# Per-slice modulation vectors, reordered first loads and a lagged first norm

**Profiler page.** The page is one execution under the profiler, slowest core; times in us unless marked ns, Lnnn a source line. Parts: engine busy times, 40 slices in busy tenths (PEclk is TensorE's granted clock), DMA queues, the critical chain, the costliest instruction groups (busy, mean ns, idle before and its releaser), DMA issues.

```text
span 2780.7 us, 45770 instructions
## 1 busy us (share of the span) xinstructions
PE 2687.7 (97%) x15906; PEld 2309.6 (83%) x15906; DVE 1986.5 (71%) x2871; ACT 1456.6 (52%) x2187; POOL 122.1 (4%) x72
## 2 busy tenths in 40 slices
PE   5999899998999989999999999999999999999999
PEld 3866678885999867788899987999877888899987
DVE  7854689996898566653699947899555753699954
ACT  3353478885555246753555525555336753455532
POOL 1432111100000000000000000000000000000000
PEclk9999799998999999999999999999999999999999
DMA  7731499993332331123233232332333113323222
GB/s 285 276 136 38 169 349 409 405 374 122 103 105 83 102 144 61 53 76 114 91 107 106 91 108 89 99 100 89 101 103 115 60 62 112 108 92 106 91 97 100
DMA packets 95245, 377.57 MB, mean 136 GB/s; under 512 B 10833, under 2 KB 11105, under 8 KB 92897
## 3 DMA queue, kind: packets, MB, share of 16 engines
q1 hardware_dynamic: 89072, 348.69, 35.7%
q0 software_dynamic: 4608, 16.78, 1.5%
q10 hardware_dynamic: 1456, 10.66, 1.0%
HBM read 363.50 MB, written 16.78 MB: 137 GB/s over the span
## 4 chain that ended last, share of the span: by engine, by line
PE 85%; DVE 6%; issue 5%; ACT 3%; DMA 0%; POOL 0%; SPq 0%; ACTq 0%; POOLq 0%; DVEq 0%
PE pb L1404 16%; PE pb L1406 15%; PE pb L1405 15%; PE pb L1789 10%; PE pb L1791 10%; PE pb L1790 10%; PE pb L1973 1%; PE pb L2005 1%; PE pb L1929 1%; PE pb L1478 1%; ACT SP L1286 1%; DVE hid L2689 1%; PE pb L1657 1%; PE pb L1982 1%; DVE SP L2841 0%
## 5 line engine op out<-in xcount | busy, mean ns | idle before, releaser
L1789 PE MATMUL pb<-bl,g_wh 128*128 128x256 f32 x2464 | 701.9, 285 | 9.7 <-DVE bl L2600 5.7
L1790 PE MATMUL pb<-bh,g_wl 128*128 128x256 f32 x2464 | 697.9, 283 | 0.0
L1791 PE MATMUL pb<-bh,g_wh 128*128 128x256 f32 x2464 | 697.8, 283 | 0.0
L1789 PEld LDWEIGHTS pb<-bl,g_wh 128*128 128x128 f32 x2464 | 473.4, 192 | 14.3 <-issue 8.2
L1790 PEld LDWEIGHTS pb<-bh,g_wl 128*128 128x128 f32 x2464 | 473.5, 192 | 1.6 <-issue 1.4
L1791 PEld LDWEIGHTS pb<-bh,g_wh 128*128 128x128 f32 x2464 | 473.6, 192 | 0.0
L2639 DVE TENSOR_TENSOR w_lo<-raw,w_hi 128x1024 fp32r<-128x1024 f32 x164 | 200.3, 1223 | 201.9 <-ACT w_hi L679 201.1
L1404 PE MATMUL pb<-hl,w_hi 128*128 128x512 f32 (+1 forms) x728 | 304.1, 418 | 20.5 <-DVE hl L2133 9.8
L679 ACT ACTIVATE w_hi<-raw 128x1024 fp32r<-128x1024 f32 x194 | 204.2, 1057 | 190.8 <-PE pb L1406 176.7
L1405 PE MATMUL pb<-hh,w_lo 128*128 128x512 f32 (+1 forms) x728 | 287.1, 394 | 0.0
L1406 PE MATMUL pb<-hh,w_hi 128*128 128x512 f32 (+1 forms) x728 | 286.9, 394 | 0.0
(11 more groups left out here) (450 smaller groups left out, 5355.6 us busy)
## 6 DMA issues: line engine op xcount, KB each, us to landing
raw<-in_wstream SPq DMA_DIRECT2D x220, 512.0 KB, 3.3
m_raw<-in_moe_stream SPq DMA_DIRECT2D x96, 512.0 KB, 6.1
g_own<-in_gu_stream SPq DMA_DIRECT2D x44, 768.0 KB, 4.2
raw<-in_gu_stream SPq DMA_DIRECT2D x44, 768.0 KB, 4.2
m_first<-in_moe_stream SPq DMA_DIRECT2D x48, 512.0 KB, 6.0
hf<-in_moe_stream SPq DMA_DIRECT2D x48, 512.0 KB, 5.2
ada_ring<-in_ada SPq DMA_DIRECT2D x8, 2048.0 KB, 8.1
g_own<-in_gu_stream SPq DMA_DIRECT2D x44, 256.0 KB, 3.1
```

Source lines behind the costliest of these rows:

```text
L1789: pe.matmul(o, lh, rl, start=first and k == 0, stop=False, skip_group_check=True)
L1790: pe.matmul(o, ll, rh, start=False, stop=False, skip_group_check=True)
L1791: m = pe.matmul(o, lh, rh, start=False, stop=k == 3, skip_group_check=True)
```

**Timings so far.**

| | us |
|---|---|
| median of 3 runs | 2786.39 |
| range of the 3 runs | 2783.6 to 2788.97 |
| the profiled execution's own time | 2782.57 |
| its span in the profile | 2780.7 |
| TensorE busy with matmuls | 2687.7 (97%) |
| VectorE busy | 1986.5 (71%) |
| ScalarE busy | 1456.6 (52%) |
| GpSimd busy | 122.1 (4%) |
| TensorE from 0 to 40 us, busy | 9.26 |

**Reference program.**

```python
def first_block(x, c, w_ada, b_ada, g_mix, w_in, ...):
    c_act = jax.nn.silu(c)
    for l in range(DEPTH):                      # DEPTH = 1
        mod = (c_act @ w_ada[l] + b_ada[l])[:, None, :]
        sh1, sc1, gt1, sh2, sc2, gt2 = jnp.split(mod, 6, axis=-1)
        h = rms_norm(x, g_mix[l]) * (1.0 + sc1) + sh1
        x = x + gt1 * token_mix(h, w_in[l], ...)      # z = h @ w_in
        ...
```

**Patch.** Five things change together. The columns of `w_ada` are laid out in pairs, the scale and the shift of one slice side by side, and are loaded in eight pieces of 1 MB with a semaphore each. The input `x` is loaded in two halves directly behind the first piece; the first weights come behind the fourth piece. VectorE makes gain and shift of a slice as soon as its two columns are summed, and starts the norm of slice k behind the sums of slice k + 4. ScalarE does the squares and the root before the high part of the first weights. TensorE waits until three slices are normed, runs four matmuls whose result is not used, and then both first tiles, with a lag of 4 instead of 5.

```diff
--- before.py
+++ after.py
@@ -148,7 +148,8 @@
 X_L = 2 * KD
 
 N_EXP, M_SLOTS, M_RAW, M_AHEAD = 12, 6, 12, 8
-M_BASE = (0,) * 6 + (80, 80, 16, 16, 16, 48)
+AHEAD = 4
+M_BASE = (16,) * 5 + (0, 80, 80, 16, 16, 16, 48)
 N_MOE = NE * N_EXP
 B_G, B_U, B_H, B_Y, B_T = 1, 2, 3, (4, 5), (6, 7)
 B_TOK = ((2, 3, 4, 5), (6, 7, 0, 2))
@@ -321,6 +322,8 @@
 
         def by_group(ap):
             return ap.rearrange("p t (g e) -> p t g e", g=NG)
+
+        gain_from = small[:, 328:328 + KD]
 
         v_cols = [stemp[:], htmp[:, 0, :], htmp[:, 1, :]]
 
@@ -442,6 +445,7 @@
         hf_ready, lg_tok, tok_ready, tab_mm, tab_ready, h_rows_out, y_zero = (sem(n) for n in (
             "hf_ready", "lg_tok", "tok_ready", "tab_mm", "tab_ready", "h_rows_out", "y_zero"))
         m_in = [sem(f"m_in{s}") for s in range(M_SLOTS)] + in_or_slot
+        first_in, x_half = m_in[0:4] + ada_in, m_in[4]
 
         m_hid, m_lod, m_used = (sem(n) for n in ("m_hid", "m_lod", "m_used"))
         (rows_in, rows_mm, gh_ready, gl_ready, m_silu, m_hidf, hidT_mm, hidT_hi, hidT_lo, y_ready, y_out, pair_add, comb_mm, x_moe,
@@ -472,17 +476,19 @@
         def _(sp):
             sp.dma_start(crow[:], bass.AP(cond.tensor, 0, [[0, P], [1, D]])).then_inc(x_in, 16)
 
-            def load_first_ada(d):
-
-                cols = slice(ADA_EACH * d, ADA_EACH * (d + 1))
-                sp.dma_start(adaw[:, cols, :], ada[:, cols, :]).then_inc(ada_in[d], 16)
+            def load_first_ada(k):
+
+                sp.dma_start(adaw[:, 2 * k:2 * k + 2, :], ada[:, 2 * k:2 * k + 2, :]).then_inc(first_in[k], 16)
 
             load_first_ada(0)
+            sp.dma_start(x[:, 0:4, :], xT[:, 0:4, :]).then_inc(x_half, 16)
+            sp.dma_start(x[:, 4:KD, :], xT[:, 4:KD, :]).then_inc(vec_in, 16)
+            for k in range(1, 4):
+                load_first_ada(k)
             for s in range(2):
                 sp.dma_start(raw[s][:], wstream[s]).then_inc(w_raw[s], 16)
-            sp.dma_start(x[:], xT).then_inc(vec_in, 16)
-            for d in range(1, ADA1 // ADA_EACH):
-                load_first_ada(d)
+            for k in range(4, KD):
+                load_first_ada(k)
 
             def stream_pair(j, g_done=None):
                 for s in range(2):
@@ -502,7 +508,7 @@
                              ada[:, bass.ds(ADA1 + ADA_EACH * d, ADA_EACH), :]).then_inc(ada_in[u], 16)
 
             stream_pair(1)
-            sp.wait_ge(mod_ready, 1)
+            sp.wait_ge(mod_ready, 3 * KD)
             for u in range(2):
                 load_ada(u, u)
             with sp.Fori(1, (ADA - ADA1) // ADA_EACH // 2) as i:
@@ -637,7 +643,7 @@
             lows(1, j0)
             low(j0, 0)
             pool.wait_ge(con_in, 16)
-            pool.wait_ge(vec_in, 48)
+            pool.wait_ge(x_in, 32)
             pool.wait_ge(ada_used, (ADA - ADA1) // ADA_EACH)
             low(j0, 1)
             for i, (j, s) in enumerate(((j0 + 1, 0), (j0 + 1, 1), (j0 + 2, 0))):
@@ -664,9 +670,9 @@
 
         @block.scalar
         def _(act):
-            act.dma_start(vec[:], vecs).then_inc(vec_in, 16)
+            act.dma_start(vec[:], vecs).then_inc(x_in, 16)
+            act.dma_start(con[:], const).then_inc(con_in, 16)
             act.dma_start(lvec_all[:], lvecs.rearrange("l p n -> p l n")).then_inc(vec_in, 16)
-            act.dma_start(con[:], const).then_inc(con_in, 16)
             for started in (*z_evac, m_silu, vT_ready):
                 act.sem_inc(started, 1)
             step = Tally(act, astep)
@@ -714,22 +720,24 @@
                         act.activation(hh[:, k, :], htmp[:, k % 2, :], ACT.Identity,
                                        bias=shift(k)).then_inc(h_hi, 1)
 
-            act.wait_ge(x_in, 16)
+            act.wait_ge(x_in, 32)
             act.activation(crow[:], crow[:], ACT.Silu).then_inc(c_act, 1)
-            for s in range(2):
-                hi(0, s, used=False)
-            act.wait_ge(vec_in, 48)
 
             step(act.activation(small[:, 8:8 + NR], V("lam", 0, NR), ACT.Abs))
             act.activation(small[:, 12:12 + NR], small[:, 8:8 + NR], ACT.Exp, scale=-1.0).then_inc(c_act, 1)
             act.preload_act_table_set(LN_EXP)
-            squares(0, lambda k: None)
+            for k in range(KD):
+                act.wait_ge(*((x_half, 16) if k < 4 else (vec_in, 32)))
+                square(0, k, sq_ring)
             norm_root(0)
             act.dma_start(lruw[:], lru_gates).then_inc(mixer_in, 16)
             act.dma_start(glaw[:], gla_gate).then_inc(mixer_in, 16)
             act.dma_start(scm[:], masks).then_inc(mixer_in, 16)
-            act.wait_ge(mod_ready, 1)
-            norm_hi(0, 0, None, shift=lambda k: modv[:, 8 + k:9 + k])
+            for s in range(2):
+                hi(0, s, used=False)
+            for k in range(KD):
+                act.wait_ge(h_tmp, k + 1)
+                act.activation(hh[:, k, :], htmp[:, k % 2, :], ACT.Identity, bias=modv[:, KD + k:KD + k + 1]).then_inc(h_hi, 1)
 
 
             for j in range(NZ // 2):
@@ -1434,6 +1442,9 @@
             def both_along_norm(ready, lag):
 
                 for k in range(KD + lag):
+                    if ready == 0 and k == 0:
+                        for s in range(2):
+                            chunk(C_WIN // 2, s)
                     if k < KD:
                         pe.wait_ge(h_ready, ready + k + 1)
                         m = mm3(pb[1][:], w_hi[0][:, k, :], w_lo[0][:, k, :], hh[:, k, :], hl[:, k, :], k == 0, k == KD - 1)
@@ -1450,9 +1461,11 @@
                 proj(pb[1 + s][:], s)
 
             for s in range(2):
-                chunk(C_WIN // 2, s)
                 pe.wait_ge(z_evac[s], 1)
-            both_along_norm(0, 5)
+            pe.wait_ge(h_ready, 3)
+            for _ in range(4):
+                pe.matmul(pb[3][:], ident, con[:, 0:T], start=True, stop=True)
+            both_along_norm(0, 4)
             with pe.Fori(1, NZ // 2) as j:
                 for s in range(2):
                     z_tile(j, s)
@@ -2147,23 +2160,44 @@
 
                 return dve.scalar_tensor_tensor(w, w, 1.0, crow[:], ALU.mult, ALU.mult, accum_out=to)
 
+            dve.wait_ge(x_in, 32)
+            step(dve.tensor_scalar(gain_from, V("b_ada", 0, KD), 1.0, None, ALU.add))
             dve.wait_ge(c_act, 1)
-            for i in range(ADA1):
-                if i % ADA_EACH == 0:
-                    dve.wait_ge(ada_in[i // ADA_EACH], 16)
-                ins = modulate(adaw[:, i, :], modv[:, i:i + 1])
-                if i == ADA_EACH - 1:
+
+            def first_low(k):
+
+                dve.wait_ge(h_hi, k + 1)
+                dve.scalar_tensor_tensor(hl[:, k, :], htmp[:, k % 2, :], modv[:, KD + k:KD + k + 1], hh[:, k, :].bitcast(F32),
+                                         ALU.add, ALU.subtract).then_inc(h_ready, 1)
+
+            def first_slice(k):
+
+                dve.wait_ge(first_in[k], 16)
+                modulate(adaw[:, 2 * k, :], modv[:, k:k + 1])
+                modulate(adaw[:, 2 * k + 1, :], modv[:, KD + k:KD + k + 1]).then_inc(mod_ready, 1)
+                dve.wait_ge(mod_ready, 3 * k + 1)
+                dve.tensor_scalar(gs[:, 0, k:k + 1], modv[:, k:k + 1], gain_from[:, k:k + 1], V("g_mix", k), ALU.add, ALU.mult
+                                  ).then_inc(mod_ready, 1)
+                dve.tensor_tensor(modv[:, KD + k:KD + k + 1], modv[:, KD + k:KD + k + 1], V("b_ada", KD + k), ALU.add).then_inc(mod_ready, 1)
+
+            for i in range(KD + AHEAD):
+                if i < KD:
+                    first_slice(i)
+                k = i - AHEAD
+                if k == 0:
                     for s in range(2):
                         dve.wait_ge(w_hid, s + 1)
                         dve.tensor_tensor(w_lo[s][:], raw[s][:], w_hi[s][:].bitcast(F32), ALU.subtract).then_inc(w_lod, 1)
-            step(ins)
-            dve.wait_ge(vec_in, 48)
-            step(dve.tensor_tensor(modv[:, 0:ADA1], modv[:, 0:ADA1], V("b_ada", 0, ADA1), ALU.add))
-            dve.scalar_tensor_tensor(gs[:, 0, :], modv[:, 0:8], 1.0, V("g_mix", 0, KD), ALU.add, ALU.mult).then_inc(mod_ready, 1)
-            dve.wait_ge(mod_ready, 1)
-            norm_h(0, 0, lambda k: gs[:, 0, k:k + 1], lambda k: modv[:, 8 + k:9 + k])
-
-
+                    dve.wait_ge(rs_ready, 1)
+                    dve.wait_ge(vec_in, 32)
+                if k >= 0:
+                    if k >= 2:
+                        dve.wait_ge(h_ready, k - 1)
+                    dve.wait_ge(mod_ready, 3 * k + 3)
+                    dve.scalar_tensor_tensor(htmp[:, k % 2, :], x[:, k, :], gs[:, 0, k:k + 1], rs[:], ALU.mult, ALU.mult).then_inc(h_tmp, 1)
+                    if k >= 1:
+                        first_low(k - 1)
+            first_low(KD - 1)
 
             dve.wait_ge(c_act, 2)
             e1, tt_, t2, po = (small[:, c:c + NR] for c in (12, 16, 20, 36))
@@ -2309,7 +2343,7 @@
             dve.wait_ge(mix_hi, 2 + GH)
```

(8 more changed lines are left out.)

**Outcome.** About level: a run takes 0.22% more time than it did.

The changed kernel takes 2791.14 us (median of 14 runs, 2789.38 to 2795.96) against 2785.28 us before (14 runs, 2783.6 to 2790.5). The ratio is 1.0022 with a 95% interval of 1.0013 to 1.003, so it is slower by 3.6 to 8.4 us. The profiled execution took 2794.08 us with a span of 2792.3 us.

What follows compares the result with a forecast made beforehand. TensorE bounds the run, waiting for VectorE at the start. First two tiles done at about 61.5 instead of 57.53 us gives +4 us; perhaps 0.4 more, a 1 us wait may vanish: 2790.4 us, range 2785 to 2796.

Steps and rivals of the forecast that it cites:

- VectorE gains nothing: VectorE's norm at the start: last low part ends at about 52 us, against 51.85 before, so no gain.
- The new waits: VectorE at the start: idles about 5 us at slice 1 behind the input and 1.7 us behind the weights.
- the small operations and their waits: VectorE's gains and shifts per slice: two added operations plus a wait, about 0.35 us a slice, 2.8 us in all.
- The hold: TensorE before the first tiles: holds off until three slices are ready, at 45.5 us.
- The four matmuls: TensorE after three slices are ready: four f32 matmuls take about 4.6 us, more at low clock, to about 50.5 us.
- The 48 useful matmuls: TensorE's first two tiles: all run in one piece at 0.227 us each, 10.9 us, to about 61.5 us.
- The small terms: TensorE's waits for weights: about 0.4 us perhaps added by the shorter lag; a later 1 us wait may vanish.
- The shorter lag: TensorE's first two tiles: lag four instead of five adds perhaps 0.4 us of wait for the next weights.
- a later wait of 1 us: TensorE, later than the first two tiles: a wait of 1 us may vanish.

**Why the prediction was right.**

The forecast was 2790.4 us, 4 us above the 2786.39 us known of the kernel before, and the loss was put on TensorE's part of the change. Measured were 2791.14 us, against 2785.28 us before in the same runs: 5.9 us slower (3.6 to 8.4). The chances were 0.64 for "same", 0.30 for slower and 0.06 for faster; the measured 0.22% is small, but clear of the noise. That forecast and median lie only 0.7 us apart is in part luck: the slow-down was 1.9 us larger than the 4 us forecast, and the kernel before came out 1.1 us lower in these runs.

**The main cause.** TensorE was made to wait until three slices were normed, and then ran four f32 matmuls whose result nobody uses, just when the slices to work on were there. The four took 6.12 us, and the third tile of z, TensorE's next work behind the first two, started at 63.14 instead of 57.27 us. With only this part added to the kernel before, the time rose by 5.6 us to 2790.1 (ratio 1.0017, 1.0008 to 1.0026). With this part taken out of the changed kernel, 1.75 us were left, in an interval that holds zero (0.9994 to 1.0012). With only the four matmuls taken out, and the wait for three slices and the lag of 4 left in, the changed kernel was level with before (2784.83 against 2784.51 us, ratio 0.9999, 0.999 to 1.0008). With the same four started when one slice was normed, it took 2786.43 us (1.0005, 0.9996 to 1.0014). So the cost is that of the four matmuls at a moment when useful work was waiting.

**VectorE gains nothing: right.** The forecast's sum said that the last low part of the norm would still end at about 52 us, since idle time only moves behind the input and eight slices pay two small operations each. It ended at 52.05 us, 51.85 before. The new waits are 4.68 us for the second slice and 2.08 us behind the weights, put at 5 and 1.7 us; the first piece landed 1.7 us sooner, put at 2; the small operations and their waits are 2.67 - 2.3 = 0.37 us a slice, put at 0.35.

**The hold: right.** The three slices for which TensorE waits were put at 45.5 us; TensorE started its four matmuls at 45.51. The forecast gave no working for this figure.

**The four matmuls: too small.** They were put at 4.6 us, "more if the clock is still low": half of the 9.26 us that eight like them take earlier in the kernel before. There the later ones run at the higher level; a matmul is two weight loads, and from 28.32 us on a matmul comes every 0.86 to 0.99 us (timeline of the kernel before):

```profile
28.32 0.30 PEld L1411 LDWEIGHTS pb<-sq,con 128*128 128x128 f32 x2 [0.69 <-ACT sq L690]
29.18 0.30 PEld L1411 LDWEIGHTS pb<-sq,con 128*128 128x128 f32 x2 [0.56 <-ACT sq L690]
```

In the changed kernel most of the four ran at the lower level of 1.2 GHz: TensorE had been idle for 23.09 us, the granted clock was 0.50 from 46 to 50 us and 0.78 in the next microsecond, and the four took 6.12 us. This is the term that was mis-sized, by 1.5 us. The 48 useful matmuls, put from about 50.5 to 61.5 us, started at 51.07 us, where their first record overlaps the end of the four, and were done when ScalarE took the next weights at 62.65 us, about 1.1 us later than forecast.

**The small terms: right.** The shorter lag was to add about 0.4 us of wait for the next weights (0.58 measured; the two kernels with a lag of 5 have no such wait, but the lag was not changed alone), and a later wait of 1 us was to vanish (1.02 us, gone). Of the 5.87 us at the third tile 4.68 us are left at the same operation of ScalarE in the mixer, at 186 us before.

**The clock in the mixer is not the cause.** It does stretch single executions. Between an operation of ScalarE in the mixer, at 186 us before, and one of GpSimd behind it, at 242 us before, lie 55.91 us in the kernel before, and as much in the two changed kernels without the four matmuls and with the four started sooner; in these three profiles the granted clock was 1.00 from 220 to 245 us. In the three profiles in which it fell there, the stretch took 57.61 us (TensorE's part alone), 59.28 us (the change without TensorE's part) and 60.97 us (the whole change). So a profile can be 1.7 to 5.1 us longer by these falls, and they come also in the kernel that is only 1.75 us slower than before.

As far as an average tells, the falls are not more frequent in the changed kernel either. The granted clock of a whole execution is on average 0.9836 in its 14 executions, 0.9834 in the 11 without TensorE's part and 0.9839 in the 11 without the four matmuls, and these two kernels take as long as the kernel before within the noise. Falls such as those in the profile after would lower it by 0.0018 (an estimate: 0.28 of 6 us and 0.26 of 13 us, over 2792 us). The average of the kernel before is higher, 0.9863, but nearly all of that lies at the start: the granted clock of the first 57 us is 0.91 in its profile and 0.79 in the one after, which makes 0.0025 of the whole (an estimate from these two windows). The Trainium skill (TensorE: Matmul & The Clock Gate, "Part 1: The HAM clock gate") says that the same kernel can show 6, 11 or 14 matmuls at the lower clock from one run to another. It says so of a kernel's start; no run here shows it of these falls.

With TensorE's part alone the delay in front of that stage, 5.78 us, already accounts for the 5.6 us of its time. In the changed kernel 4.68 us are shown in the trace in front of it; the median's 5.9 us has an interval from 3.6 to 8.4 us, which includes them.

**Why raising the clock beforehand did not pay.** The four matmuls do raise the clock: behind them the useful ones come every 0.23 us. But without them, the useful ones ran from the same 45.5 us, 0.43 us apart, and their clock rose at about 51 us too. Thirteen useful matmuls had been started by then. At the lower clock these thirteen take 13 x 0.43 = 5.6 us and at the higher one 13 x 0.23 = 3.0 us, so at most 2.6 us could be won for 6.12 us of work; the third tile came 3.5 us sooner without them. Started at 37.58 us, with one slice normed and TensorE otherwise mostly waiting, the same four delayed nothing at this point: the third tile started at 57.37 us.

**What stays open.** The kernel with the four matmuls at the earlier place still took 1.9 us more than before (interval -1.1 to 3.9 us). A wait for weights at 80 us was 2.38 us there, 1.99 us in the change without TensorE's part, and 1.02 us before. GpSimd starts the low part of these weights only 0.51 and 0.31 us later than before, but TensorE goes on 3.57 and 3.59 us behind that start instead of 2.51 us, so most of it lies in GpSimd's operation. Why that takes longer was not tried. The lag of 4 and the wait for three slices were not timed one by one.

**What to carry to other kernels.**

Matmuls that only raise the clock delayed nothing at the first tiles as long as TensorE would have waited anyway; as soon as real operands are ready they must beat what the real work would have lost at the lower clock, and real work raised the clock here as well. Here six microseconds of them bought at most 2.6. When work is spread out to feed an engine sooner, add up the feeding engine's own work first: if that sum is unchanged, the last item comes no sooner, however the first ones are arranged.

**What the runs showed of the hardware.**

An f32 matmul of 128 by 512 that is not rounded first cost about four times a rounded one: at the lower clock its weight loads, two to a matmul, came 0.85 us apart, while rounded matmuls came 0.43 us apart (in the changed kernel without the four matmuls, from 46 to 51 us). These are the weight loads of the four unused matmuls in the timeline of the kernel after:

```profile
46.50 0.34 PEld L1467 LDWEIGHTS pb<-con 128*128 128x128 f32 x1 [0.52 <-issue]
47.35 0.34 PEld L1467 LDWEIGHTS pb<-con 128*128 128x128 f32 x1 [0.52 <-issue]
```

The Trainium skill (FP8 and Floating Point Precision, "TensorE Precision Notes") says that true FP32 takes four passes through the array; 2 x 0.85 = 1.7 us against 0.43 us agrees. A second thing that was not expected is the size of what falls of the clock cost in a stage of the mixer: a stretch that took 55.91 us in three profiles without a fall took 57.61, 59.28 and 60.97 us in three with falls. The longest is 5 us more, nearly as much as the whole effect of the change.
